# Last down projection as two 64-row arrays

## What was changed

For the first nine of the eleven units of the last down projection, `row_products` is replaced by `half_row_products`. Each 128-row matmul becomes two 64-row ones, over partitions 0 to 63 and 64 to 127. In the first half of a unit (`swap` 0) the upper rows go to token tile 0 and the lower rows to token tile 1; in the second half they change over. The two thus always add into different PSUM banks. A semaphore `half_group` (and `unit_used` at a unit's end) keeps a bank from being written from one half before the other has left it. The last two units stay in the 128-row form.

```diff
+            def half_row_products(u, a, kt0, n, act_hi, act_lo):
+
+
+                s, upper, lower = u % RING, slice(0, P // 2), slice(P // 2, P)
+                pe.wait_ge(lo_ready, split_count(u, 0))
+                for swap in range(TOK):
+                    for h in range(2):
+                        if swap:
+                            pe.wait_ge(S("half_group"), 3 * n + h + 1)
+                        elif n == 0:
+                            for t in range(TOK):
+                                wait_acc_free(a + t, h)
+                        elif h == 0:
+                            pe.wait_ge(S("half_group"), 3 * n)
+                        else:
+                            pe.wait_ge(unit_used, u)
+                        for k in range(2):
+                            c = slice(k * D + h * COLS, k * D + (h + 1) * COLS)
+                            for i, (act, w) in enumerate(((act_hi, lo[s]), (act_hi, hi[s]), (act_lo, hi[s]))):
+                                for t, rows in ((swap, upper), (1 - swap, lower)):
+                                    last = mm(acc[(a + t) % 2][h][:], act[rows, kt0 + k, t * P:(t + 1) * P],
+                                              w[rows, c], start=n == swap == k == i == 0, stop=False)
+                        if (swap, h) != (1, 1):
+                            last.then_inc(S("half_group"), 1)
+                return last
...
                     for step in needs(rows[i]):
                         wait_rows(step)
+                    if p is None:
+                        half_row_products(u0 + i, a0, rows[i], i, act_hi, act_lo).then_inc(unit_used, 1)
+                        continue
                     part(i, 0)
                     part(i, 1).then_inc(unit_used, 1)
```

## The computation

```python
def _swiglu(h, w_gate_up, w_down):
    g, u = jnp.split(h @ w_gate_up, 2, axis=-1)
    return (jax.nn.silu(g) * u) @ w_down          # (256 x 2816) @ (2816 x 1024)

for i in range(DEPTH):
    x = x + mix
    x = x + _swiglu(_rmsnorm(x, ffn_norm_g[i]), ffn_w_gate_up[i], ffn_w_down[i])
```

## The kernel as it stood

| | |
|---|---|
| median of 3 runs | 796.82 us (796.76 to 796.97) |
| profiled execution | 797.0 us, span 795.1 us |
| TensorE matmul busy | 790.4 us (99%), 3734 instructions |
| TensorE weight load busy | 658.3 us (83%) |
| VectorE busy | 620.1 us (78%) |
| ScalarE busy | 435.5 us (55%) |
| DMA | 141.38 MB, mean 178 GB/s |
| chain that ended last | TensorE 98% |

### One profiled run, no edit

How to read it: one execution, slowest core, us unless ns; L and a number is a source line. 1 busy time by engine, 2 the same in 40 slices (tenths; PEclk the granted TensorE clock), 3 DMA queues, 4 the chain that set the end, 5 groups by cost and what they waited for, 6 DMA issues and landing times.

```text
span 795.1 us, 9712 instructions
## 1 busy us (share of the span) xinstructions
PE 790.4 (99%) x3734; PEld 658.3 (83%) x3734; DVE 620.1 (78%) x939; ACT 435.5 (55%) x517; POOL 65.9 (8%) x94
## 2 busy tenths in 40 slices
PE   9999999999999999999999999999999999999998
PEld 6988888888888888888888888888888888888886
DVE  5698899887757788888978878758657778888862
ACT  5677774476436455454337676666653735445430
POOL 4010032410000000000000000124230000000000
PEclk9999999999999999999999999999999999999999
DMA  7854456533546666655546545443445566565561
GB/s 247 292 164 158 162 196 217 193 131 121 183 144 199 201 194 183 205 197 178 208 159 212 167 153 164 152 159 108 157 155 163 168 203 193 183 208 193 179 209 54
DMA packets 85309, 141.38 MB, mean 178 GB/s; under 512 B 3422, under 2 KB 50688, under 8 KB 85264
## 3 DMA queue, kind: packets, MB, share of 16 engines
q1 hardware_dynamic: 84272, 139.60, 53.3%
q10 hardware_dynamic: 608, 1.06, 0.4%
q0 software_dynamic: 384, 0.11, 0.1%
HBM read 139.68 MB, written 1.07 MB: 177 GB/s over the span
## 4 chain that ended last, share of the span: by engine, by line
PE 98%; DMA 1%; ACT 1%; SPq 0%; DVE 0%; issue 0%; ACTq 0%
PE acc L1361 29%; PE acc L1363 29%; PE acc L1362 29%; PE bank L1358 4%; PE bank L1479 1%; DMA xr<-in_x 1%; PE bank L1524 1%; PE bank L1507 1%; PE bank L1552 1%; PE bank L1530 1%; PE bank L1542 1%; PE bank L1553 0%; PE bank L1531 0%; PE bank L1489 0%; PE bank L1485 0%; ACT sq L691 0%
## 5 line engine op out<-in xcount | busy, mean ns | idle before, releaser
L1019 DVE TENSOR_TENSOR lo<-raw,hi 128x2048 fp32r<-128x2048 f32 (+2 forms) x130 | 292.9, 2258 | 64.1 <-ACT hi L691 62.9
L691 ACT ACTIVATE hi<-raw 128x2048 fp32r<-128x2048 f32 (+2 forms) x130 | 242.6, 1874 | 85.4 <-DMA raw<-in_ffn_w_gate_up 43.0
L1361 PE MATMUL acc<-lo,aT_hi 128*128 128x512 f32 (+1 forms) x664 | 259.0, 390 | 0.4 <-DVE lo L1019 0.4
L1363 PE MATMUL acc<-hi,aT_lo 128*128 128x512 f32 (+1 forms) x664 | 255.5, 385 | 0.0
L1362 PE MATMUL acc<-hi,aT_hi 128*128 128x512 f32 (+1 forms) x664 | 255.1, 384 | 0.0
L1361 PEld LDWEIGHTS acc<-lo,aT_hi 128*128 128x128 f32 x664 | 124.7, 188 | 25.5 <-DVE lo L1019 0.8
L1363 PEld LDWEIGHTS acc<-hi,aT_lo 128*128 128x128 f32 x664 | 124.6, 188 | 25.2
L1362 PEld LDWEIGHTS acc<-hi,aT_hi 128*128 128x128 f32 x664 | 124.8, 188 | 24.0
L1230 DVE STREAM_TRANSPOSE uT<-un 32x256 f32<-32x256 f32 (+1 forms) x192 | 79.4, 413 | 3.1
L1361 PE MATMUL acc<-lo,uT_hi 128*128 128x512 f32 x176 | 68.6, 390 | 0.0
L1363 PE MATMUL acc<-hi,uT_lo 128*128 128x512 f32 x176 | 68.5, 389 | 0.0
(11 more groups left out here) (212 smaller groups left out, 858.2 us busy)
## 6 DMA issues: line engine op xcount, KB each, us to landing
raw<-in_ffn_w_gate_up SPq DMA_DIRECT2D x88, 512.0 KB, 4.7
raw<-in_ffn_w_down SPq DMA_DIRECT2D x22, 1024.0 KB, 4.9
raw<-in_sb_w_in SPq DMA_DIRECT2D x20, 1024.0 KB, 5.1
raw<-in_ssd_w_in SPq DMA_DIRECT2D x14, 1024.0 KB, 5.1
raw<-in_mem_w_kv SPq DMA_DIRECT2D x8, 1024.0 KB, 5.1
raw<-in_ssd_w_out SPq DMA_DIRECT2D x8, 1024.0 KB, 4.9
raw<-in_sb_w_out SPq DMA_DIRECT2D x8, 1024.0 KB, 5.0
seg<-cs_rows SPq DMA_DIRECT2D x6, 384.0 KB, 4.8
```

What stands on the lines that cost most here:

```text
L691: return nc.scalar.activation(out_, in_, func, **k)
L1019: v.tensor_tensor(lo[w % RING][:, c], raw[w % RING][:, c], hi[w % RING][:, c].bitcast(F), ALU.subtract).then_inc(lo_ready, 1)
L1361: mm(ps, stat_hi, mov_lo, start=first, stop=False)
L1363: return mm(ps, stat_lo, mov_hi, start=False, stop=last)
```

## Forecast, written ahead of the run

TensorE's matmul pace was taken to bound the last down projection. With slots unchanged and new waits free, 796.8 + 0.3 us for form changes gave 797.1 us, range 794.0 to 806.0.

## Timing with the edit

The edit hardly moved the run time (+0.49%).

The changed kernel took 800.36 us (median of 10 executions, 799.57 to 803.4), beside 796.9 us (796.51 to 797.75) for the kernel before in the same rounds: ratio 1.0049, 95% interval 1.0036 to 1.0062. It is 3.5 us slower.

The account below looks back on a forecast made before the run.

Parts of the forecast that it names:

- halves that don't overlap: Less likely rival in the last down projection: the halves don't overlap at all, 49 us more, 846 us.
- TensorE sets the pace in the last down projection: Last down projection: TensorE busy in every stretch, weights there early, one 128x512 matmul every 0.227 us.
- A slot of two 64-row matmuls takes as long as one 128-row matmul: In 216 slots of nine units: unchanged at 0.227 us if both halves stream side by side; thought likelier than a gain.
- the 13 ns: Each matmul's time beyond 213 ns for 512 columns; if hidden under the other half's stream, at most 2.9 us won.
- The new waits are on groups that ended six pairs earlier and should cost nothing: The change's added waits in the last down projection: on groups ended six pairs earlier, expected to cost nothing.
- Two form changes cost 0.2 to 0.4 us: Changing the array's form twice: 0.2 to 0.4 us, about one matmul's 0.39 us each way or less.
- Slower by weight loads that run as one stream: Strongest slower rival: loads start 122 ns apart, two take 244 ns, 216 slots grow 17 ns each, 800.5 us.

## Looking back

### Why the prediction was right in its range and missed the main cost

The main cause is one wait. In the changed kernel the first matmul pair of the last down projection writes a PSUM bank of each token tile at once. The bank of token tile 1 is one that the last FFN block has filled, and it is free only when VectorE has multiplied its content out (`un`, 0.48 us). That instruction's inputs were ready at 730.19 us, but in VectorE's program it stands behind four transposes and a weight split of 2.29 us, and it was done at 734.11 us. TensorE, which had been due to go on at 732.24 us, went on at 734.26 us: a standstill of 2.02 us. The kernel before, with this wait alone added and no 64-row matmul in it, lost 3.0 us (ratio 1.0037); the change without this wait, eight of nine units still in the 64-row form, measured 1.0003 times the kernel before.

Predicted were 797.1 us in a range of 794.0 to 806.0, and 800.36 us were measured, inside the range and 3.3 us above the likeliest case. "Slower by over 0.2%" had the highest of the three chances, 0.40, but for costs of weight loads and of halves that don't overlap, which did not come. Point by point:

- *TensorE sets the pace in the last down projection.* Right: from its first to its last matmul this phase took 59.62 us before for 264 matmuls, and 59.99 us after for as many slots.
- *A slot of two 64-row matmuls takes as long as one 128-row matmul, since each half still exchanges its weights.* The size was right: 0.2266 us a slot against 0.227. The reason, that the 13 ns over 512 columns at 2.4 GHz are paid inside each half, fits but was not isolated by any run.
- *The new waits are on groups that ended six pairs earlier and should cost nothing.* This is the step that failed. It holds for the waits between half units, where no idle time is found. It overlooked the first unit, where the code waits not for a group of matmuls but for `wait_acc_free` of both tiles. The line was in the diff. It cost 2.02 us where the prediction had put nothing. In the kernel before, the bank is free at 733.78 us, 1.87 us after the phase begins, and the twelve matmuls of token tile 0 (2.7 us) covered that; a pair that writes both tiles at once has no such cover.
- *Two form changes cost 0.2 to 0.4 us.* Near: the phase took 0.37 us more in the changed kernel's trace, where the way in lies behind the wait, and 0.49 us more, above the estimate, in the one whose first unit kept the 128-row form, where both changes lie in full load. They are seen as steps of 0.31 to 0.38 us in place of 0.227. The Trainium skill, TensorEngine Tiling (Array Packing), Key Properties, says that changing the tiling mode drains TensorE, while another tile of the same mode doesn't; these wider steps agree with it.
- *Slower by weight loads that run as one stream, 244 ns a slot, 800.5 us.* The time came out almost as this rival had it, by coincidence: the slots were 0.2266 us and not 0.244. (Its 800.5 also leaves out the 0.3 us of form changes that the forecast counts; with them it would be 800.8.) A right total is no support for a mechanism; the distance between starts tells it. In the steady stretch the loads come in pairs of 0.24 us, each load being 0.184 us, so the second starts some 0.06 us behind the first, and each ends before the matmul that needs it.
- *The clock* was not in the prediction. It is the likely second part of the loss: in 7 of 14 executions of the change the mean granted clock was 0.998. The trace of one such execution of the kernel with the wait alone shows what it can be: after the 2.0 us standstill the granted clock fell to 1.2 GHz within half a microsecond of the first matmul and stayed there until 738.8 us, the matmuls 0.43 us apart, and 1.70 us were lost. That the change's own lowered executions look the same was not seen in a trace, since each profile of it had the full clock; their mean clock is equal.

What stays open: at the same mean clock of 0.998 three executions of the changed kernel took 801.29 to 801.51 us and four took 803.17 to 803.4 us (an eighth, outside the medians, 801.15 us); a lowered stretch of 1.7 us on top of 799.6 us explains only those near 801 us. With the standstill filled by idle matmuls no execution showed 0.998, but 5 of 10 still took 801.2 to 801.7 us, four of them at 0.999 and one at 1.0; as one execution of the kernel before took 796.63 us at 0.999, that figure explains nothing, and the cause of these five is open. So the standstill is shown to be followed by the low clock in one trace, and 0.998 is absent in all 33 listed executions of the two kernels without the wait; that filling the standstill cures more than this is not shown.

### What to carry to other kernels

When one instruction group is made to write several accumulators at once, list for each when its last reader is done: the old order of the work may have been what hid an eviction (here twelve matmuls, 2.7 us, over the 1.9 us until the bank was free). Look too at what the engine that frees the bank does first: here VectorE split weights for 2.29 us ahead of a 0.48 us instruction whose inputs were ready. Had that instruction run right behind the transposes, at 731.4 us, the bank would by these rows have been free at about 731.9 us, before TensorE was due at 732.24 us; that is an estimate, and no run tried the order. A wait at the border of two phases is not covered by the argument that holds in the steady loop, so read the first iteration by itself. And price a standstill of a TensorE-bound kernel at more than its length, since the clock may fall behind it (here 2.0 us, and 1.7 us more in the one execution whose trace shows it).

### What the runs showed of the hardware that was not expected

- Two 64-row matmuls of 512 columns on different row halves run fully side by side: 432 in 216 slots of 0.2266 us, the pace of 128-row ones. They win nothing over one 128-row matmul, as each does half of its work.
- The two of a pair settle at a distance that differs from trace to trace and leaves the pace the same. One record is 0.386 us long, and at 760 us a pair's records span 0.39 us in the kernel whose first unit kept the 128-row form, 0.40 us in the first trace with the standstill filled, and 0.42 and 0.44 us in two traces of the changed kernel. The starts are thus between 0.00 and 0.06 us apart. The Trainium skill, TensorE: Matmul & The Clock Gate, Why this matters for your kernels, states at most 4 ns between the starts of matmuls that run side by side on distinct row groups; the first trace agrees, the others are wider.
- A standstill of 2.0 us in the midst of full load was followed, in the one execution with a lowered clock that was traced, by about 3.4 us at half the clock, worked out from mean granted clocks of 0.56 between 735.1 and 738.8 us and 0.98 between 738.8 and 742.2 us. In other executions with the same wait the clock stayed at its full level.
